# Two-part down tiles from the first one on, with their sums inside the best-sixteen chain

### Which function is being tuned?

```python
def peer(h, w_q, keys1, keys2, expert_down, expert_up):
    q = jnp.einsum('btd,dq->btq', h, w_q).reshape(B, T, H, 2, PEER_DQ // 2)
    s1 = jnp.einsum('bthc,kc->bthk', q[..., 0, :], keys1).astype(jnp.float32)
    s2 = jnp.einsum('bthc,kc->bthk', q[..., 1, :], keys2).astype(jnp.float32)
    v1, i1 = lax.top_k(s1, K)
    v2, i2 = lax.top_k(s2, K)
    cand = (v1[..., :, None] + v2[..., None, :]).reshape(B, T, H, K * K)
    cidx = (i1[..., :, None] * PEER_NKEYS + i2[..., None, :]).reshape(B, T, H, K * K)
    top_s, pos = lax.top_k(cand, K)
    idx = jnp.take_along_axis(cidx, pos, axis=-1)
    g = jax.nn.softmax(top_s, axis=-1).astype(h.dtype)
    ...
        u = expert_down[ii]
        a = jax.nn.gelu(jnp.einsum('pd,ped->pe', xx, u), approximate=False)
        vv = expert_up[ii]
        return jnp.einsum('pe,ped->pd', gg * a, vv)
```

### What was edited?

All of the first 64 down tiles take the two-part form. TensorE puts their products into four banks in turn until tile 52 and into two from there on, and waits for the sum (`expert_sum`) rather than the Gelu while there are four. The sums of the first 58 tiles stand inside VectorE's best-sixteen chain: `between` adds up estimated microseconds of the chain and places one sum per 2.05. The comparisons of the chain use two banks instead of four, in steps of one list instead of two, and its large reduction is cut into four per half. ScalarE's Gelu always reads the sum. TensorE waits for `chosen` after 58 tiles instead of 56.

```diff
-SUMMED_AT = 44
+CHOSEN_AT = 58
+FOUR_UNTIL = 52
...
             def expert_units(c, i):
-                if c < SUMMED_AT:
-                    act.wait_ge(tile_used, k + (T_PEER + c + 1))
-                else:
-                    act.wait_ge(S("expert_sum"), k + (c - SUMMED_AT + 1))
+                act.wait_ge(S("expert_sum"), k + (c + 1))
...
-                src = bank[(4 if c < SUMMED_AT else 1) + c % 2][:, 0:T]
+                src = bank[1 + c % 2][:, 0:T]
...
-            EXP_AT = 40
+            EXP_AT = 44
...
-            def expert_f(c, i):
+            def expert_f(c, i, banks=4):
                 k = i * R if i is not None else 0
-                if i is not None or c >= 2:
-                    pe.wait_ge(S("expert_act"), k + (c - 1))
-                f_tile(c % R, k + (T_PEER + c + 1), bank[4 + c % 2][:, 0:T])
+                if i is not None or c >= banks:
+                    pe.wait_ge(S("expert_act") if banks == 2 else S("expert_sum"), k + (c + 1 - banks))
+                f_tile_wide(c % R, k + (T_PEER + c + 1), bank[4 + c % banks][:, :])
...
-            with pe.Fori(0, SUMMED_AT // R - 1) as i:
+            with pe.Fori(0, FOUR_UNTIL // R - 1) as i:
                 for u in range(R):
                     expert_f(R + u, i)
...
-            CHOSEN_AT = 56
-            with pe.Fori(0, (CHOSEN_AT - SUMMED_AT) // R) as i:
-                for u in range(R):
-                    expert_f_wide(SUMMED_AT + u, i)
+            for c in range(FOUR_UNTIL, CHOSEN_AT):
+                pe.wait_ge(S("expert_sum"), c - 1 if c >= FOUR_UNTIL + 2 else c + 1 - R)
+                expert_f(c, None, 2)
 
             pe.wait_ge(S("chosen"), 1)
...
-            with pe.Fori(0, (HALF - CHOSEN_AT) // R) as i:
-                for u in range(R):
-                    expert_f_wide(CHOSEN_AT + u, i)
+            for c in range(CHOSEN_AT, HALF):
+                expert_f(c, None, 2)
...
+            def summed(c, i):
+                k = 0 if i is None else i * R
+                v.wait_ge(tile_used, k + (T_PEER + c + 1))
+                if c >= 2:
+                    v.wait_ge(S("expert_act"), k + (c - 1))
+                both_ = bank[4 + c % (4 if c < FOUR_UNTIL and i is None else 2)][:, :].rearrange("p (a t) -> p t a", a=2)
+                nc.vector.tensor_reduce(bank[1 + c % 2][:, 0:T], both_, AX.X, ALU.add).then_inc(S("expert_sum"), 1)
+
+            spent, sums_made = [-1.0], [0]
+
+            def between(us):
+                spent[0] += us
+                if spent[0] >= 2.05:
+                    spent[0] -= 2.05
+                    summed(sums_made[0], None)
+                    sums_made[0] += 1
 
-            def best16(vals, work, top_v, top_i, lists):
+            def best16(vals, work, top_v, top_i, lists, us):
                 for n in lists:
                     own(nc.vector.max(top_v[:, n, 0:8], vals[:, n, :]))
+                    between(us - 0.01)
...
                     own(nc.vector.match_replace(work[:, n, :], top_v[:, n, 0:8], vals[:, n, :], LOWEST))
+                    between(2 * us + 0.16)
...
                     own(nc.vector.max(top_v[:, n, 8:16], work[:, n, :]))
+                    between(us - 0.01)
...
                     own(nc.vector.max_index(top_i[:, n, 8:16].bitcast(U32), top_v[:, n, 8:16], work[:, n, :]))
+                    between(us + 0.08)
...
-            best16(scs, scr, pv, pI, range(32))
+            best16(scs, scr, pv, pI, range(32), 0.2)
             own(nc.vector.tensor_copy(pIf, pI.bitcast(U32))); own.sync()
+            between(0.5)
...
                     own(ttt(dst[:, :, at:at + n], a1[:, :, a:a + 1].to_broadcast([P, 16, n]), a2[:, :, 0:n], ALU.add))
+                    between(0.8)
...
-            best16(cand, cand2, tv, tp, range(16))
+            between(0.6)
+            best16(cand, cand2, tv, tp, range(16), 0.13)
...
-            pairs_iota = bank[6][:, 0:NPAIR]
+            pairs_iota = bank[0][:, 8 * NPAIR:9 * NPAIR]
             own(nc.vector.tensor_copy(pairs_iota, iot[:, 0:NPAIR])); own.sync()
+            between(2.5)
...
-                for l in range(0, 8, 2):
-                    hits = [bank[j][...] for j in range(4)]
-                    for j in range(4):
+                for l in range(8):
+                    hits = [bank[j][...] for j in (0, 3)]
+                    for j in range(2):
                         own(ttt(hits[j], ..., ALU.is_equal))
+                        between(0.51)
                     own.sync()
-                    for j in range(4):
+                    for j in range(2):
                         own(ttt(e4[:, l + j // 2, ks], hits[j], ..., ALU.mult))
+                        between(0.51)
                     own.sync()
-                own(nc.vector.tensor_reduce(tid[:, ls, :].rearrange("p a b -> p (a b)"), eqs, AX.X, ALU.add))
+                    if l % 2:
+                        at = slice(8 * tt + l - 1, 8 * tt + l + 1)
+                        own(nc.vector.tensor_reduce(tid[:, at, :].rearrange("p a b -> p (a b)"),
+                                                    eqs[:, 16 * (l - 1):16 * (l + 1), :], AX.X, ALU.add))
+                        between(1.73)
                 own.sync()
             own(nc.vector.tensor_copy(tiu.bitcast(U32), tid)); own.sync()
             own(tsc(tp.bitcast(U32), tiu.bitcast(U32), 7, None, ALU.logical_shift_right))
             own(tsc(tiu.bitcast(U32), tiu.bitcast(U32), 127, None, ALU.bitwise_and)); own.sync()
+            between(2.08)
             own(nc.vector.tensor_copy(t1f, tp.bitcast(U32)))
             own(nc.vector.tensor_copy(t2f, tiu.bitcast(U32)))
+            between(2.08)
 
             v.wait_ge(S("top_exp"), 1)
             own(nc.vector.tensor_reduce(tsm, tg, AX.X, ALU.add)); own.sync()
             own(nc.vector.reciprocal(trs, tsm)); own.sync()
             own(tsc(trs, trs, WEIGHT_SCALE, None, ALU.mult)); own.sync()
             ttt(tg, tg, trs.unsqueeze(2).to_broadcast([P, 16, 16]), ALU.mult).then_inc(S("chosen"), 1)
...
-            for c in range(SUMMED_AT, SUMMED_AT + R):
+            for c in range(sums_made[0], CHOSEN_AT):
                 summed(c, None)
-            with v.Fori(0, (56 - SUMMED_AT) // R - 1) as i:
-                for u in range(R):
-                    summed(SUMMED_AT + R + u, i)
             v.wait_ge(S("chosen_T"), 1)
...
             v.wait_ge(S("weighted"), 2)
+            summed(CHOSEN_AT, None)
...
             for q in range(R):
-                summed(56 + q, None)
+                summed(CHOSEN_AT + 1 + q, None)
                 onehots(0, q, None)
-            for c in range(60, HALF):
+            for c in range(CHOSEN_AT + 5, HALF):
                 summed(c, None)
```

More of the change, by code:

```diff
@@ L953, in _ @@
             nc.scalar.activation(tg, tg, ACT.Exp).then_inc(S("top_exp"), 1)
-            for c in range(EXP_AT, SUMMED_AT):
-                expert_units(c, None)
-            with act.Fori(0, (HALF - SUMMED_AT) // R) as i:
+            with act.Fori(0, (HALF - EXP_AT) // R) as i:
                 for u in range(R):
-                    expert_units(SUMMED_AT + u, i)
+                    expert_units(EXP_AT + u, i)
             act.wait_ge(S("weighted"), 2)
@@ L1643, in _ @@
             for u in range(R):
-                expert_f_wide(HALF + u, None)
+                expert_f(HALF + u, None, 2)
             with pe.Fori(0, HALF // R - 1) as i:
@@ L1647, in _ @@
                 for u in range(R, 2 * R):
-                    expert_f_wide(HALF + u, i)
+                    expert_f(HALF + u, i, 2)
             def expert_m(c, i, per=R, **kw):
@@ L2325, in _ @@
             v.wait_ge(S("iota_in"), 16)
-            pairs_iota = bank[6][:, 0:NPAIR]
+            pairs_iota = bank[0][:, 8 * NPAIR:9 * NPAIR]
             own(nc.vector.tensor_copy(pairs_iota, iot[:, 0:NPAIR])); own.sync()
+            between(2.5)
             for tt in range(TT):
-                ls = slice(8 * tt, 8 * tt + 8)
                 e4 = eqs.rearrange("p (l k) n -> p l k n", l=8)
-                for l in range(0, 8, 2):
-                    hits = [bank[j][:, 0:8 * NPAIR].rearrange("p (k n) -> p k n", n=NPAIR) for j in range(4)]
-                    for j in range(4):
+                for l in range(8):
+                    hits = [bank[j][:, 0:8 * NPAIR].rearrange("p (k n) -> p k n", n=NPAIR) for j in (0, 3)]
+                    for j in range(2):
                         ks = slice(8 * (j % 2), 8 * (j % 2) + 8)
@@ L2431, in lower_ahead @@
                         .then_inc(S("u_lo"), 1)
-                v.wait_ge(S("expert_sum"), N_PEER - 1 - SUMMED_AT)
+                v.wait_ge(S("expert_sum"), N_PEER - 1)
                 nc.vector.tensor_copy(bank[4][:, 0:P], bank[0][:, 0:P]).then_inc(S("counts_moved"), 1)
```

### What did one profiled run look like?

The page is one execution under the profiler, slowest core; times in us unless marked ns, Lnnn a source line. Parts: engine busy times, 40 slices in busy tenths (PEclk is TensorE's granted clock), DMA queues, the critical chain, the costliest instruction groups (busy, mean ns, idle before and its releaser), DMA issues.

```text
span 1329.9 us, 25684 instructions
## 1 busy us (share of the span) xinstructions
PE 1314.2 (99%) x8196; PEld 1137.5 (86%) x8196; DVE 769.7 (58%) x1681; ACT 705.7 (53%) x1138; POOL 1055.6 (79%) x466
## 2 busy tenths in 40 slices
PE   9999999999999999999999999999999999999997
PEld 8888888888788887899999888888888888888886
DVE  4765644446425634279992588888787777211113
ACT  7455655556365455445564444444555555565664
POOL 6665698887897876968888877877878777888885
PEclk9999999999999999999999999999999999999999
DMA  8554687774657544745555555555555555665552
GB/s 298 197 184 164 218 314 287 287 276 130 244 192 285 188 161 143 258 143 188 177 187 176 189 173 175 173 167 169 178 181 173 173 173 179 234 202 193 196 195 95
DMA packets 73132, 263.19 MB, mean 198 GB/s; under 512 B 8224, under 2 KB 9120, under 8 KB 72704
## 3 DMA queue, kind: packets, MB, share of 16 engines
q1 hardware_dynamic: 73088, 262.63, 57.5%
HBM read 259.98 MB, written 2.62 MB: 197 GB/s over the span
## 4 chain that ended last, share of the span: by engine, by line
PE 93%; DVE 3%; issue 2%; POOL 1%; ACT 1%; DMA 0%; SPq 0%; POOLq 0%; ACTq 0%; DVEq 0%
PE bank L1082 16%; PE bank L1084 15%; PE bank L1083 15%; PE bank L1046 15%; PE bank L1049 9%; PE bank L1026 4%; PE bank L1030 4%; PE bank L1027 4%; PE bank L1606 2%; PE bank L1050 2%; POOL wlo L477 1%; PE bank L1226 1%; PE bank L1588 1%; DMA ident<-iota 0%; PE bank L1498 0%
## 5 line engine op out<-in xcount | busy, mean ns | idle before, releaser
L477 POOL TENSOR_TENSOR wlo<-raw,whi 128x1024 fp32r<-128x1024 f32 x432 | 1040.6, 2420 | 245.1 <-ACT whi L555 243.6
L555 ACT ACTIVATE whi<-raw 128x1024 fp32r<-128x1024 f32 x432 | 455.1, 1057 | 290.7 <-PE bank L1084 225.3
L1082 PE MATMUL bank<-whi,xhl 128*128 128x512 f32 x792 | 312.6, 395 | 2.1 <-POOL wlo L477 1.5
L1084 PE MATMUL bank<-whi,xhl 128*128 128x512 f32 x792 | 308.7, 390 | 0.0
L1083 PE MATMUL bank<-wlo,xhl 128*128 128x512 f32 x792 | 308.2, 389 | 0.0
L1046 PE MATMUL bank<-xhl,whi 128*128 128x512 f32 x931 | 236.5, 393 | 0.2 <-DVE arena L1794 0.2
L1046 PEld LDWEIGHTS bank<-xhl,whi 128*128 128x128 f32 x931 | 173.8, 188 | 34.6 <-DVE arena L1794 0.5
L1082 PEld LDWEIGHTS bank<-whi,xhl 128*128 128x128 f32 x792 | 148.7, 188 | 34.7 <-POOL wlo L477 2.2
L1084 PEld LDWEIGHTS bank<-whi,xhl 128*128 128x128 f32 x792 | 148.7, 188 | 31.5
L1083 PEld LDWEIGHTS bank<-wlo,xhl 128*128 128x128 f32 x792 | 148.8, 188 | 29.7
L1049 PEld LDWEIGHTS bank<-xhl,wlo 128*128 128x128 f32 x1064 | 145.1, 190 | 10.4
(11 more groups left out here) (343 smaller groups left out, 1497.2 us busy)
## 6 DMA issues: line engine op xcount, KB each, us to landing
raw<-stream SPq DMA_DIRECT2D x432, 512.0 KB, 3.3
arena<-ada SPq DMA_DIRECT2D x48, 512.0 KB, 4.8
arena<-rows SPq DMA_DIRECT2D x5, 512.0 KB, 7.6
xs<-x SPq DMA_DIRECT2D x2, 512.0 KB, 6.4
arena<-rows SPq DMA_DIRECT2D x1, 1024.0 KB, 6.8
x_spill<-xs SPq DMA_DIRECT2D x1, 1024.0 KB, 6.2
xs<-x_spill SPq DMA_DIRECT2D x1, 1024.0 KB, 5.4
arena<-hgmask SPq DMA_DIRECT2D x1, 512.0 KB, 7.2
```

Of the source, the lines that this page charges most:

```text
L477: nc.gpsimd.tensor_tensor(wlo[:, slot, :], raw[:, slot, :], whi[:, slot, :].bitcast(F32), ALU.subtract).then_inc(lo_done, 1)
L555: nc.scalar.activation(whi[:, slot, :], raw[:, slot, :], ACT.Copy).then_inc(hi_done, 1)
L1082: nc.tensor.matmul(bank[b][:, :], ah[:, ts], whi[:, slot, cs], start=start, stop=False)
L1084: last = nc.tensor.matmul(bank[b][:, :], al[:, ts], whi[:, slot, cs], start=False, stop=final)
```

### What were the times without the change?

| | before |
|---|---|
| median of three runs | 1330.65 us |
| the profiled execution's own time | 1331.66 us |
| its span in the profile | 1329.9 us |
| TensorE busy (matmul) | 1314.2 us, 99% |
| VectorE busy | 769.7 us, 58% |
| ScalarE busy | 705.7 us, 53% |
| GpSimd busy | 1055.6 us, 79% |
| granted TensorE clock, mean | 0.999 of full speed |
| TensorE's share of the chain that ended last | 93% |

### What happened to the run time?

New time over old: 1.0013, so close to no change.

| | before | after |
|---|---|---|
| median, 22 runs of each | 1330.24 us (1329.05 to 1331.79) | 1332.16 us (1329.63 to 1334.09) |
| the profiled execution's own time | 1331.66 us | 1331.12 us |
| its span in the profile | 1329.9 us | 1329.3 us |
| mean granted TensorE clock of that execution | 0.999 | 0.999 |

The ratio is 1.0013, with a 95% interval of 1.0007 to 1.0019: the kernel became about 1.9 us slower. A trace can therefore show the mechanism here, but the size has to come from the runs.

A forecast was written before the change was run, and what follows sets the result against it. TensorE was taken to bound the stretch: 3.7 us gained on 44 tiles less 3.0 us standing still for `chosen` gives 0.7 us gained, 1330.0 us, range 1328.5 to 1333.2 us.

The forecast's parts named there:

- The gain: TensorE, first 64 down tiles: 44 converted tiles save 0.085 us each, 3.7 us in all.
- The wait for `chosen`: TensorE behind tile 57: stands still at least 2.2 us until VectorE's chain ends; put at 3 us.
- the two terms named for it: VectorE after tile 57: its last sum, 0.7 us, then 1.4 us of closing steps before `chosen`.
- The four banks keep the unevenness of the sums off TensorE before that: TensorE before its wait for `chosen` behind tile 57: no standstill from uneven sums; no cost entered.
- The strongest counter-case: VectorE's chain: sums cost 0.80 us, `chosen` near 748, TensorE idles about 6.6, 1333.6 us; slower by over 0.2%: chance 0.17.
- The long steps just ahead of the last two sums: End of VectorE's chain: with them, TensorE's standstill was put at 3 us instead of at least 2.2 us.

The follow-up runs named there:

- second trace: The changed kernel run again with no edit, beside the kernel before: 1332.03 us, ratio 1.0008 (0.9999 to 1.0017).

### Why was the prediction wrong?

The forecast was 0.7 us faster, 1330.0 us; measured were 1.9 us slower (1332.16 against 1330.24 us, ratio 1.0013). The time lies in the range, the direction does not fit.

- **The main cause.** Converting 44 tiles frees 3.9 us of TensorE, and the sums that pay for it, put into VectorE's chain, make TensorE stand still. In the first trace it waits 2.50 us for `chosen`, the semaphore at the end of VectorE's chain, since the sum of tile 57 and 1.4 us of softmax steps come between that tile's end and the semaphore, and 1.04 us ahead of tile 54. That gives the gain back. In a second trace the granted clock falls behind the standstill, which costs another 1.6 us: 2.5 + 1.0 + 1.6 - 3.9 = 1.2 us, against measured losses of 1.9 us and, in a comparison not clear of noise by itself, 1.5 us. The traces place the difference in this part of the kernel: from the first matmul of the first down tile to the first weight matmul behind tile 63 it is 183.3 us before, 183.6 us in the first trace of the changed kernel, 185.1 us in the second, with the clock's fall, and 179.5 us with two sums behind the chain's end. That last kernel shows the cause: with the sums all in place, but those of tiles 56 and 57 behind the chain's end, the chain's last steps through PSUM and no table load in ScalarE's loop, TensorE does not wait, and it took 1326.83 us, 3.5 us less than before. The same kernel with these two sums ahead of the chain's end waited 2.09 us and took 1328.82 us.
- **The gain, right.** 3.7 us were put down for 44 tiles at 2.88 against 2.79 us, with 0.085 us a tile where the trace shows 0.087. With all sums of the first 58 tiles left out the kernel took 1326.61 us, 3.9 us less than before.
- **The wait for `chosen`, right in kind and nearly in size.** At least 2.2 us were expected (the two terms named for it, 0.7 and 1.4 us, make 2.1), and 3 us put into the sum, because the last sum stands ahead of the semaphore; 2.50 us were found. With the chain's last steps through PSUM and no table load in the loop the wait was 2.09 us: about 2.1 us come from the order alone.
- **The step that failed: the sum had only one standstill and no price behind it.** "The four banks keep the unevenness of the sums off TensorE before that" does not hold from tile 52 on, where two banks are left and TensorE waits for the Gelu, no longer for the sum alone. Tile 54 waited 1.04 us for the Gelu of tile 52, delayed by a 1.28 us table load that the changed loop repeats every fourth tile; with four Gelu units ahead of the loop, as the kernel before had them, this wait was gone. And after the wait for `chosen` TensorE was taken to go on at full speed. In the second trace of the changed kernel the granted clock was 0.88 and 0.78 in the two stretches of 5 us there, and seven matmuls took 3.12 instead of 1.86 us. In that comparison executions of the changed kernel at a mean clock of 0.999 took 1330.66 us, the kernel before 1330.51 us; those at 0.998 took 1332.2 us. The Trainium skill, "TensorE: Matmul & The Clock Gate", section "What's actually happening", says that the lower of two clocks is the default and that activity releases the higher. The second trace agrees: its only fall, to 0.88 and 0.78, stands right behind the standstill of 2.49 us. In the first the clock stayed at 1.00 behind one of 2.50 us.
- **The strongest counter-case, not what happened.** Sums of 0.80 us each, with their waits, were to make the chain late, for 1333.6 us, a time outside the forecast's own range. In the chain a sum takes 0.60 us from its start to the next step's (741.62 - 741.01 = 0.61, 742.62 - 742.02 = 0.60), and VectorE waited 2.4 us in all for TensorE's tiles along the way to the chain's end.
- **"The long steps just ahead of the last two sums" are not long by themselves.** They took 1.76 and 2.37 us in the changed kernel; with their values in PSUM the same two took 0.42 and 0.43 us. Here they delayed the last sum by about 0.4 us (2.50 against 2.09 us of waiting).

What stays open: of the timed executions only the mean clock is known, not where it fell. The counts suggest that it falls more often with the longer standstills: 16 of 22 and 7 of 11 executions of the changed kernel were at 0.998 or less, 3 of 11 with a single wait of 2.09 us, and all 11 of the two kernels that waited 4.3 and 7.1 us. But kernels that do not wait here are not free of it: 5 of 21 and 4 of 17 executions of the kernel before, 2 of 10 with all sums left out, and 4 of 7 with two sums behind the chain's end, one of which had its fall at 350 us, far from the change. A fall was not varied by itself, so how much of the 1.9 us it makes is argued, not shown: in the first comparison the six executions at 0.999 were 0.9 us above the kernel before. With the sums of tiles 54 to 57 left out the kernel was 4.1 us slower than before; its waiting of 4.3 us and its clock's fall explain about 3.

### What carries over to other kernels?

When work moves from the busiest engine to one with a long chain, look at what that chain must still do between the last thing it waits for and the semaphore that the busiest engine asks for: that stretch is paid in full, however much slack the chain had. Put the part that nobody asks for yet behind the semaphore; here moving two sums behind it, in a chain whose last steps no longer wait for GpSimd, was worth 2.0 us. Allow for a standstill of TensorE to cost more than its length, here 1.6 us more in one of two traces, and ask of every wait that is taken away what ran in its shadow: with one of 1 us removed, this kernel became 4.4 us slower.

### What did the runs show of the hardware?

- Small VectorE steps with all operands in SBUF, the on-chip memory beside PSUM (which holds the banks), can be held until a GpSimd instruction ends. A TENSOR_SCALAR on 128x16 values took 2.28 us and a TENSOR_TENSOR on 128x256 2.51 us, each to about the end of a GpSimd subtraction of some 2.4 us, instead of 0.17 and 0.42 us; casts took up to 2.47 us instead of 0.28. With one side in PSUM (the tensor-scalar with both) the same steps took 0.18 to 0.43 us while GpSimd was subtracting all the time. TENSOR_REDUCE was not held up: its eight steps on 128x1600 values in the changed kernel took 1.82 us on average, also where GpSimd subtracted throughout. The Trainium skill, "SBUF — State Buffer", section "Who interferes with whom", says that VectorE's copies, casts and tensor-scalar steps, and steps with two SBUF inputs, can contend with GpSimd for a shared pair of ports that the first comer holds for its whole instruction. These traces agree: the step of 2.28 us began 0.1 us behind the start of a GpSimd subtraction and ended about when it did.
- In the eight traces of this case the granted clock fell in four, each time in one place, right behind a standstill of TensorE: of 2.12 us (0.69 in the next 5 us), 2.49 us (0.88 and 0.78 in two stretches), 4.33 us (0.76 and 0.55) and 7.14 us (0.55 and 0.77). Behind standstills of 2.09 and 2.50 us in two other traces it stayed at 1.00. The same seven matmuls took 3.12 us behind the fall of 0.88 and 0.78, and 1.86 us where the clock held.
- A table load of 1.28 us recurred in every turn of a ScalarE loop that was entered with another table (717.07, 728.36 and 741.84 us in the changed kernel). With one copy of the body ahead of the loop the loop had none.
